# Two selection shares per step moved forward, and one lot's order of tiles, in a one-core layer pair with product-key experts

**Profile.** One profiled execution on the slowest core, in us unless ns is written; L12 is line 12 of the kernel. 1 busy time (PEld: TensorE's weight loads), 2 busy tenths in 40 slices (PEclk: granted clock), 3 DMA queues, 4 the chain that ended last, 5 costly groups with the idle time before them and its releaser, 6 DMA issues.

```text
span 3128.2 us, 40620 instructions
## 1 busy us (share of the span) xinstructions
PE 3066.6 (98%) x13738; PEld 2468.9 (79%) x13738; DVE 1933.6 (62%) x2787; ACT 711.4 (23%) x1253; POOL 2332.9 (75%) x1127
## 2 busy tenths in 40 slices
PE   8999999999999999999999999999999998899998
PEld 6788777788878888888888888888888775578886
DVE  6488646221253788988875466666767567776621
ACT  3244223220022122121222111111111355332201
POOL 6833654677776889998998888888888762378876
PEclk9999999999999999999999999999999999899999
DMA  4211221233332455444556766666666421123232
GB/s 145 94 48 54 93 69 57 75 96 122 107 94 87 139 185 185 173 167 162 186 184 222 218 188 186 188 186 188 186 188 187 128 80 34 34 88 100 94 94 74
DMA packets 245543, 405.63 MB, mean 130 GB/s; under 512 B 145600, under 2 KB 145728, under 8 KB 244160
## 3 DMA queue, kind: packets, MB, share of 16 engines
q1 hardware_dynamic: 224560, 331.68, 34.6%
q10 hardware_dynamic: 20880, 72.62, 6.0%
HBM read 335.04 MB, written 69.21 MB: 129 GB/s over the span
## 4 chain that ended last, share of the span: by engine, by line
PE 93%; DVE 4%; POOL 1%; issue 1%; ACT 1%; DMA 0%; POOLq 0%; SPq 0%; ACTq 0%; DVEq 0%
PE bank L596 20%; PE bank L598 20%; PE bank L597 20%; PE banks L596 6%; PE banks L598 6%; PE banks L597 6%; PE banks L894 2%; PE banks L745 2%; PE banks L709 1%; PE banks L711 1%; PE banks L710 1%; PE banks L810 1%; PE banks L801 1%; PE bank L771 1%; POOL w_lo L505 1%
## 5 line engine op out<-in xcount | busy, mean ns | idle before, releaser
L503 POOL TENSOR_TENSOR w_hi<-w_raw,ones 128x1024 fp32r<-128x1024 f32 x492 | 954.7, 1940 | 685.2 <-PE bank L598 482.1
L505 POOL TENSOR_TENSOR w_lo<-w_raw,w_hi 128x1024 fp32r<-128x1024 f32 x492 | 1231.7, 2503 | 38.6
L596 PE MATMUL bank<-h_hi,w_hi 128*128 128x512 f32 x2000 | 792.0, 396 | 9.3 <-DVE h_lo L1877 7.1
L598 PE MATMUL bank<-h_hi,w_lo 128*128 128x512 f32 x2000 | 779.7, 390 | 0.0
L597 PE MATMUL bank<-h_lo,w_hi 128*128 128x512 f32 x2000 | 778.5, 389 | 0.0
L596 PEld LDWEIGHTS bank<-h_hi,w_hi 128*128 128x128 f32 x2000 | 375.8, 188 | 92.9 <-DVE h_lo L1877 13.9
L598 PEld LDWEIGHTS bank<-h_hi,w_lo 128*128 128x128 f32 x2000 | 375.3, 188 | 80.6
L597 PEld LDWEIGHTS bank<-h_lo,w_hi 128*128 128x128 f32 x2000 | 375.9, 188 | 74.8 <-issue 2.2
L2364 DVE TENSOR_TENSOR ew_lo<-expert_w,ew_hi 128x512 fp32r<-128x512 f32 x128 | 249.5, 1988 | 186.2 <-ACT ew_hi L1584 182.4
L2360 DVE TENSOR_TENSOR expert_w<-acts_in,gates_in 128x512 f32<-128x512 f32 x128 | 239.6, 1907 | 70.4 <-DMA gates_in<-gates 55.5
L2293 DVE TENSOR_TENSOR hot<-bank,tab 128x512 fp32r<-128x512 f32 x256 | 164.5, 684 | 84.2 <-PE banks L894 83.5
(11 more groups left out here) (443 smaller groups left out, 4562.3 us busy)
## 6 DMA issues: line engine op xcount, KB each, us to landing
w_raw<-weights SPq DMA_DIRECT2D x494, 512.0 KB, 3.6
acts<-act_out_stage ACTq DMA_DIRECT2D x128, 256.0 KB, 2.9
gates<-gate_stage ACTq DMA_DIRECT2D x8, 4096.0 KB, 13.1
acts_in<-acts SPq DMA_DIRECT2D x128, 256.0 KB, 4.3
gates_in<-gates SPq DMA_DIRECT2D x128, 256.0 KB, 4.8
resid<-x SPq DMA_DIRECT2D x4, 512.0 KB, 7.8
resid<-x ACTq DMA_DIRECT2D x4, 512.0 KB, 6.2
out<-final SPq DMA_DIRECT2D x3, 512.0 KB, 2.6
```

Source lines behind the costliest of these rows:

```text
L503: nc.gpsimd.tensor_tensor(w_hi[:, pair, :], w_raw[:, slot, :], one_col.to_broadcast((P, 1024)), ALU.mult).then_inc(hi_split, 1)
L505: nc.gpsimd.tensor_tensor(w_lo[:, pair, :], w_raw[:, slot, :], f32(w_hi[:, pair, :]), ALU.subtract).then_inc(split_done, 1)
L596: mm(out_, hi, rhs_hi, start=first, stop=False)
L598: return mm(out_, lo, rhs_hi, start=False, stop=last)
```

**Starting point.**

- time, median of 3 (lowest, highest): 3130.82 us (3129.96, 3130.89)
- the profiled execution's own time, and its span: 3129.96 us, 3128.2 us
- granted TensorE clock, mean: 0.994
- TensorE busy: 3066.6 us, 98%
- GpSimd busy: 2332.9 us, 75%
- VectorE busy: 1933.6 us, 62%
- ScalarE busy: 711.4 us, 23%

**Task.**

```python
def peer_ffn(h, w_q, sub_keys, expert_u, expert_v):
    q = (ht @ w_q).astype(jnp.float32).reshape(T, PEER_HEADS, 2, PEER_HALF)      # 8 heads, 2 halves
    s = jnp.einsum('thpd,hpkd->thpk', q, sub_keys.astype(jnp.float32))
    top_s, top_i = lax.top_k(s, PEER_TOPK)                                       # 16 of 128, per half
    cand = top_s[:, :, 0, :, None] + top_s[:, :, 1, None, :]
    cand_idx = top_i[:, :, 0, :, None] * PEER_NKEYS + top_i[:, :, 1, None, :]
    best_s, best_c = lax.top_k(cand.reshape(T, PEER_HEADS, PEER_TOPK * PEER_TOPK), PEER_TOPK)
    expert_idx = jnp.take_along_axis(...)
    gates = jax.nn.softmax(best_s, axis=-1)
    ...
        act = jax.nn.gelu(jnp.einsum('td,thkd->thk', xb, u).astype(jnp.float32))
        w = (gb * act).astype(xb.dtype)
        return jnp.einsum('thk,thkd->td', w, v)
```

**Patch.** The selection for the next block is dealt out to the 16 parts in another way, and the seventh lot has the same 11 tiles in another order. Nothing is added or left out.

| part | before | after |
|---|---|---|
| 1 | halves 0 to 4 | halves 0 to 6 |
| 2 | halves 5 to 8 | halves 7 to 13 |
| 4 | halves 9 to 13 | halves 14, 15 and the candidates |
| 5 | halves 14, 15 and the candidates | choose, heads 0 to 3 |
| 6 | choose, heads 0 to 3 | choose, heads 4 to 7 |
| 7 | choose, heads 4 to 7 | places |
| 9 | places | pick_keys 0 |
| 10 | pick_keys 0 | picked 0, pick_keys 1 |
| 12 | picked 0, pick_keys 1 | picked 1 |
| 13 | picked 1, chosen_gates | chosen_gates |

```diff
-LOT_TILES = ((2, 2, 2, 1, 2, 2, 2, 2), (2, 2, 2, 1, 2, 2, 1, 2)) * 3 + ((2, 1, 1, 1, 2, 1, 1, 2), (2, 1, 1, 2, 1, 1, 1, 1))
+LOT_TILES = ((2, 2, 2, 1, 2, 2, 2, 2), (2, 2, 2, 1, 2, 2, 1, 2)) * 3 + ((1, 1, 2, 1, 1, 2, 1, 2), (2, 1, 1, 2, 1, 1, 1, 1))
...
             if tt + 1 < TT:
-                if part in (1, 2, 4, 5):
-                    choose_halves(tt + 1, *{1: (0, 5), 2: (5, 9), 4: (9, 14), 5: (14, 16)}[part])
+                if part in (1, 2, 4):
+                    choose_halves(tt + 1, *{1: (0, 7), 2: (7, 14), 4: (14, 16)}[part])
+                elif part == 5:
+                    choose(0, PEER_HEADS // 2)
                 elif part == 6:
-                    choose(0, PEER_HEADS // 2)
+                    choose(PEER_HEADS // 2)
                 elif part == 7:
-                    choose(PEER_HEADS // 2)
+                    places(tt + 1)
                 elif part == 9:
-                    places(tt + 1)
+                    pick_keys(tt + 1, 0)
                 elif part == 10:
-                    pick_keys(tt + 1, 0)
-                elif part == 12:
                     picked(0)
                     pick_keys(tt + 1, 1)
+                elif part == 12:
+                    picked(1)
                 elif part == 13:
-                    picked(1)
                     chosen_gates()
```

**After the run.** Change in run time: +0.76%.

| | before | after |
|---|---|---|
| time, median (lowest, highest) | 3130.83 us (3129.96, 3130.89) | 3153.09 us (3152.20, 3153.74) |
| ratio, 95% interval | | 1.0076 [1.0063, 1.0088] |
| span of the profiled execution | 3128.2 us | 3151.1 us |
| TensorE busy | 3066.6 us | 3072.4 us |
| VectorE busy | 1933.6 us | 1947.7 us |

The change costs 22.3 us. The forecast was slower by 13.2 us, at 3144 us, and its range ended at 3148.

The account below looks back on a forecast made before the run. TensorE was taken as the bound, busy throughout and stopped only by a late hot pair. 3130.8 + 11.7 (three blocks) + 1.8 (seventh lot) = 3144.3 us; predicted 3144 us, range 3139 to 3148, chance 0.92 slower.

Parts of the forecast that it names:

- VectorE's lateness: Parts 1 and 2, ahead of one-tile step 3: seven halves take 8.8 us each, so part 2 ends near 1275.1 us.
- only the pairs were followed to TensorE: Step 4: pairs ready near 1279.0 us, gating one takes 1.0 us; TensorE gets the second half at 1280.1 us.
- The prediction's term for a block: TensorE gets step 4's pairs 3.9 us late in each of three blocks, 11.7 us in all.
- the seventh lot: One-tile step now first: VectorE waits for the gates' store, the pairs behind it come late; estimated 1.8 us.
- the tenths that the prediction had one-tile steps give back: Fewer one-tile steps in a row were to give back some tenths of a microsecond.
- the other shares: Other moved shares fit their steps; places (8 us) overruns in part 7, but part 8 does no selection.
- The prediction's rival: Overrun swallowed between pair's building and use, calmer later parts: about 3130 us; chances 0.05 within 0.2%, 0.03 faster.

**Why the prediction was right in its sign and wrong in its size.**

**The main cause.** The kernel went from 3130.8 to 3153.1 us, 22.3 us longer. VectorE now does seven of the 16 halves of the selection (a half is one top-16 search) in each of the two steps that precede a one-tile step, step 3 of each block of 16 steps. It is then about 5 us late with the next pairs of one-hot matrices (in the second block it begins them at 1283.14 us, TensorE had released them by 1278.2 us) when TensorE, after a step of 6.4 instead of 11.9 us, asks for the next batches. In each of the first three blocks TensorE stands idle 4.3 us there and afterwards runs its matmuls at half the clock for most of 3.7 us, which costs another 1.85 us. With this redistribution alone the kernel took 3150.1 us, 20.8 us over the kernel before; with five and four halves put back in the two steps, and the left-out ones replaced by short copies, 3134.9 us, with waits of 0.9 us and the clock at full speed. With six halves in both steps and nothing left out the wait was 2.1 us.

**Right: VectorE's lateness.** The prediction priced seven halves at 8.8 us from the groups of five and four, and they took 8.8 us. (The two groups lie 1.2 us apart, not the 1.17 that it used; that moves the price by 0.1 us.) It had the second pair of one-hot matrices gated, that is multiplied by its gates, 3.9 us after TensorE would want it. On the kernel after, that pair was gated at 1288.19 us, where TensorE had run out of work at 1283.89 us; less the 0.5 us of the first batch this is 3.8 us.

**Wrong: only the pairs were followed to TensorE, not the banks.** A batch waits for two things of VectorE: the pair, and the PSUM banks (the memory that the batch is written to) that the summing of the step before sets free. VectorE does that sum behind both pairs, so the banks came last: the first pair was gated at 1286.33 us, the sum of the first batch ended at about 1288.1 us, and TensorE started at 1288.15. The first batch came 1.8 us later than its pair allowed. The second counts for the end: its pair was gated at 1288.19 us, its sum ended at 1288.92 us, so the banks cost it 0.7 us. With the sums cut short and put ahead of the pairs, so that the banks came free early, the first wait fell from 4.3 to 2.7 us and was ended by GpSimd's gating, so the banks had been the last to come. The total did not fall (3151.5 us, against 3150.1 with the new dealing of the selection alone): the second pair, 0.6 us later beside the sum of constants that filled the time in that kernel, held the second batch for 1.3 to 1.8 us. This is a missing edge, and a small term: 0.7 us a block, read from the trace and not shown by a run.

**Wrong: the clock was left out.** The prediction's term for a block, 3.9 us, priced TensorE's idle time and put its restart at nothing. The three blocks lasted 6.6 to 6.8 us longer each, and the clock was the largest part of the difference. The granted clock fell from 1.00 (2.4 GHz) to 0.50 (1.2 GHz) right after the 4.3 us of idle time; the matmuls came every 0.43 us where they come every 0.23, until some 3.8 us after the restart. Step 4 with its two tiles then lasts 13.80 us instead of 11.95, 1.85 us in each of three blocks, and once more in the seventh lot. The Trainium skill, in "TensorE: Matmul & The Clock Gate", section "What's actually happening", says that the throttled state is the default and that activity releases it, with two levels, 1.2 and 2.4 GHz. This trace agrees: in this stage the clock is at 1.00 throughout before the change, and after it the 0.50 stands only behind the three waits of 4.3 us and the one of 2.2 us. A forecast that has TensorE wait should add the price of the restart. With six halves in both steps the wait was 2.1 us, and the clock fell behind one of three such waits, where it cost 1.6 us.

**Right in its place, wrong in its path and too small: the seventh lot.** The prediction gave 1.8 us, an estimate without a working, to the one-tile step that now comes first, because VectorE waits there for the store of the gates before it goes on. It had the next pairs come late, a step further on. In fact the sum that stands behind the store frees the banks of the very next batches: TensorE waited 2.2 and 0.2 us already ahead of the lot's second step, and the clock was 0.53 from 1612.5 to 1616 us. The lot lasted 4.2 us longer; the tenths that the prediction had one-tile steps give back are not to be seen. With the lot's order changed alone the kernel took 3132.9 us, 3.6 us over the kernel before.

**Wrong, small: the other shares do not all fit.** The prediction let the moved shares of parts 5 to 13 pass. Places in part 7 did no harm, as forecast: no matmul of steps 8 and 9 waited. One share costs: with picked and pick_keys in part 10, TensorE waits 0.2 us ahead of the second batch of step 12, and the block loses 0.4 us there.

**The sum.** Per block 4.3 us of idle time, 1.85 to 1.9 us of slow clock and 0.4 us at step 12 make about 6.6 us, three times 20, and the seventh lot adds 2.4 us of waits and 1.8 us of slow clock: 24.3 us. In the traces the last step of the stage starts at 1706.12 us before and 1731.70 us after, 25.6 us apart, of which 1.2 us were there already ahead of the stage; that agrees. The spans differ by 22.9 us: 2.7 us come back in the second expert layer and behind it, without a wait that would name the cause. From its first product to its last that layer took 715.6 us before, 713.7 us after, 713.5 us with the selection alone and 714.6 us with the lot's order alone, though its code is the same in all of them; why is left open.

**What would have turned it the other way.** The prediction's rival, that the overrun is swallowed between the building of a pair and its use and the time stays near 3130 us, had no room. Before the change the sum that frees the banks of step 4 ended at 1275.76 us, and TensorE started the batches at 1275.72 and 1276.2 us. The second pair was gated at 1275.96 us. So the slack of the second batch was 0.2 us by its pair and 0.4 us by its banks, against a lateness of 4 us.

**What to carry to other kernels.**

When side work is dealt out to the steps of a saturated engine, size each share by the step that follows it and not by the mean, and follow every semaphore of the consumer: the data it reads and the buffer it overwrites may come from the same engine in an order that makes the buffer the later one. A wait of TensorE of some 4 us cost some 40% more in clock here; one of 2 us did so only in some cases: with six halves in both steps behind one of three waits of 2.1 us, and behind the wait of 2.2 us in the seventh lot. Before a cause is called removed, look at where the time goes next: with five and four halves in the two steps and the short copies put into the step behind the one-tile step, the waits of 4.3 us were gone, and the kernel still took 3146.9 us, because GpSimd, held up by the late pairs, split the weights of the next tiles too late.

**What the runs showed of the hardware.**

Small VectorE instructions had two very different durations, by what GpSimd was doing. In the run with six, six and four halves, second block, VectorE and GpSimd:

```profile
1318.39 1.89 DVE L2228 COPY denom<-best_s 128x8 f32<-128x8 f32 x1
```
```profile
1318.36 1.89 POOL L503 TENSOR_TENSOR w_hi<-w_raw,ones 128x1024 fp32r<-128x1024 f32 x1 [1.02 <-PE bank L598]
```

The copy of 8 columns took 1.89 us and ended within 0.05 us of the GpSimd instruction that had begun just before it; in the first block of the same run it took 0.17 us. The two additions that make the candidates (L2219) took 1.15 us together in the first block and 2.87 us in the second. The Trainium skill, in "SBUF — State Buffer", section "Who interferes with whom", says that VectorE's copies, casts and tensor_scalar can run in two-port modes, in which whichever of VectorE and GpSimd issues first has the port pair that they share for its whole instruction and the other blocks; and that a VectorE instruction with two SBUF inputs contends with a GpSimd instruction that reads SBUF. The pair of rows above agrees with the first of the two. The length of a selection share thus depends here on where it meets GpSimd's splits, which can let a share fit in one block and overrun in another; how much of the waits for weight splits in steps 8 and 9 is owed to it was not measured by itself.
